# Exchange of rotary halves on VectorE instead of TensorE in an eight-core encoder layer

## The edit

The three products with the permutation and their semaphores go, and so does the permutation in `cst_a`. VectorE moves the halves itself: a shuffle that permutes the partitions within each group of 32 writes the exchanged halves into `by_sin`, and the product with the sine is then done in place there. A wait on VectorE's own earlier instructions is put in front of that product, in every call of `rotate`, those for the retention keys and queries too. TensorE keeps a wait for the copy of the projection whose bank is written next.

```diff
+EXCHANGE = [(d + HALF_A) % ROPE_DIM if d < ROPE_DIM else d for d in range(32)]
-A_PERM_A, A_FREQ_R, A_FREQ_A, A_FREQ_PRE = 0, P, P + 1, P + 2
+A_FREQ_R, A_FREQ_A, A_FREQ_PRE = 0, 1, 2
...
-            pe.wait_ge(cst_a_s, 16)
-            perm_a = cst_a[:, A_PERM_A:A_PERM_A + P]
-
-            def swap_k():
-                pe.wait_ge(raw_ak, 1)
-                mm(bank(5)[:, 0:WIN], perm_a, ak_raw[:, :], start=True, stop=True).then_inc(swap_ak, 1)
-
-            def swap_q(j):
-
-                pe.wait_ge(raw_aq, j + 1)
-                mm(bank((1, 4)[j])[:, 0:2 * QW], perm_a, aq_raw[:, 2 * j:2 * j + 2, :].rearrange("p n t -> p (n t)"),
-                   start=True, stop=True).then_inc(swap_aq, 1)
-
-            project("rq", bank(4), proj_rq, swap_k)
+            project("rq", bank(4), proj_rq)
             project("aq0", bank(6), proj_aq)
             pe.wait_ge(raw_rk, 2)
-            project("aq1", bank(7), proj_aq, lambda: swap_q(0))
-            pe.wait_ge(rot_ak, 1)
+            project("aq1", bank(7), proj_aq)
+            project("rg0", bank(5), proj_rg)
+            pe.wait_ge(raw_aq, 1)
+            project("rg1", bank(6), proj_rg)
             pe.wait_ge(raw_rq, 1)
-            project("rg0", bank(5), proj_rg, lambda: swap_q(1))
-            project("rg1", bank(6), proj_rg)
...
                 a, b = (t[:, 0:n * width].rearrange("p (n t) -> p n t", n=n) for t in (by_cos, by_sin))
+                if swapped is None:
+                    own(V.stream_shuffle(b, raw, EXCHANGE))
+                    swapped = by_sin[:, 0:n * width]
                 own(V.tensor_tensor(a, raw, c, ALU.mult))
+                settle()
                 own(V.tensor_tensor(b, swapped.rearrange("p (n t) -> p n t", n=n), s, ALU.mult))
...
             dve.wait_ge(raw_ak, 1)
-            dve.wait_ge(swap_ak, 1)
             dve.wait_ge(filled, FILLS)
-            a, b = rotate(ak_raw[:, :].unsqueeze(1), bank(5)[:, 0:WIN], trig_a, slice(0, WIN), 1)
+            a, b = rotate(ak_raw[:, :].unsqueeze(1), None, trig_a, slice(0, WIN), 1)
...
                 dve.wait_ge(raw_aq, j + 1)
-                dve.wait_ge(swap_aq, j + 1)
-                a, b = rotate(aq_raw[:, 2 * j:2 * j + 2, :], bank((1, 4)[j])[:, 0:2 * QW], trig_a, slice(Q0, WIN), 2,
+                a, b = rotate(aq_raw[:, 2 * j:2 * j + 2, :], None, trig_a, slice(Q0, WIN), 2,
                               (rot_aq, 1) if j else (rot_ak, 1))
```

More of the change, by code:

```diff
@@ L245, in build @@
         raw_rk, raw_ak, raw_rq, raw_aq = (sem("raw_" + n) for n in ("rk", "ak", "rq", "aq"))
-        swap_rk, swap_ak, swap_rq, swap_aq = (sem("swap_" + n) for n in ("rk", "ak", "rq", "aq"))
+        swap_rk, swap_rq = sem("swap_rk"), sem("swap_rq")
         rot_rk, rot_ak, rot_rq, rot_aq = (sem("rot_" + n) for n in ("rk", "ak", "rq", "aq"))
@@ L402, in _, with project @@
             last.then_inc(proj_v, 1)
-            def project(u, dst, done, between=None):
+            def project(u, dst, done):
                 wait_unit(pe, u)
@@ L409, in project @@
                     last = columns(dst[:, n * QW:(n + 1) * QW], lambda k: w[:, k, n * P:(n + 1) * P], queries)
-                    if n == 0 and between is not None:
-                        between()
                 last.then_inc(done, 1)
-            pe.wait_ge(cst_a_s, 16)
-            perm_a = cst_a[:, A_PERM_A:A_PERM_A + P]
-            def swap_k():
-                pe.wait_ge(raw_ak, 1)
-                mm(bank(5)[:, 0:WIN], perm_a, ak_raw[:, :], start=True, stop=True).then_inc(swap_ak, 1)
-            def swap_q(j):
-                pe.wait_ge(raw_aq, j + 1)
-                mm(bank((1, 4)[j])[:, 0:2 * QW], perm_a, aq_raw[:, 2 * j:2 * j + 2, :].rearrange("p n t -> p (n t)"),
-                   start=True, stop=True).then_inc(swap_aq, 1)
-            project("rq", bank(4), proj_rq, swap_k)
+            project("rq", bank(4), proj_rq)
             project("aq0", bank(6), proj_aq)
             pe.wait_ge(raw_rk, 2)
-            project("aq1", bank(7), proj_aq, lambda: swap_q(0))
-            pe.wait_ge(rot_ak, 1)
+            project("aq1", bank(7), proj_aq)
+            project("rg0", bank(5), proj_rg)
+            pe.wait_ge(raw_aq, 1)
+            project("rg1", bank(6), proj_rg)
             pe.wait_ge(raw_rq, 1)
-            project("rg0", bank(5), proj_rg, lambda: swap_q(1))
-            project("rg1", bank(6), proj_rg)
             def att_scores():
@@ L1367, in constants @@
     d = np.arange(P) % RET_QK
-    swap_a = np.arange(P) - d + np.where(d < ROPE_DIM, (d + HALF_A) % ROPE_DIM, d)
-    a[swap_a, A_PERM_A + np.arange(P)] = 1.0
     ret = 10000.0 ** -(np.arange(HALF_R, dtype=np.float32) * np.float32(1 / (HALF_R - 1))).astype(np.float64)
```

## What the kernel has to compute

```python
def rotary(t, pos, inv_freq, rot_dim):
    half = rot_dim // 2
    ang = pos.astype(jnp.float32)[:, :, None] * inv_freq
    cos, sin = jnp.cos(ang)[:, :, None, :], jnp.sin(ang)[:, :, None, :]
    t1, t2 = t[..., :half], t[..., half:rot_dim]
    return jnp.concatenate([t1 * cos - t2 * sin, t2 * cos + t1 * sin, t[..., rot_dim:]], axis=-1)

# sliding_window_sink_attention: ATT_HEAD_DIM = 64, ROPE_DIM = 16
q = rotary(q, pos, inv_freq, ROPE_DIM)
k = rotary(k, pos, inv_freq, ROPE_DIM)
```

## The kernel as it stood

| | |
|---|---|
| time, median of 3 | 262.54 us (261.66 to 283.78) |
| profiled execution: its own time | 261.24 us |
| profiled execution: span of the slowest core | 259.5 us (cores 258.2 to 259.5) |
| TensorE (PE) busy | 251.1 us, 97% of the span |
| VectorE (DVE) busy | 166.7 us, 64% |
| ScalarE (ACT) busy | 102.9 us, 40% |
| the chain that ended last: shares | PE 93%, DMA 3%, DVE 2%, ACT's queue 1% |
| granted TensorE clock, 10 to 238.8 us | 1.00 |

### Its profile

The page is one execution under the profiler, slowest core; times in us unless marked ns, Lnnn a source line. Parts: engine busy times, 40 slices in busy tenths (PEclk is TensorE's granted clock), DMA queues, the critical chain, the costliest instruction groups (busy, mean ns, idle before and its releaser), DMA issues.

```text
span 259.5 us, 5419 instructions; the slowest of 8 cores (258.2 to 259.5 us)
## 1 busy us (share of the span) xinstructions
PE 251.1 (97%) x1890; PEld 234.8 (90%) x1890; DVE 166.7 (64%) x351; ACT 102.9 (40%) x202; POOL 3.8 (1%) x15
## 2 busy tenths in 40 slices
PE   7799999999999999999999999999999999999894
PEld 7689999789999999999699999999999999997783
DVE  0089684888784462464576676778778668878613
ACT  0223120799312120412764445645644463561231
POOL 2000020000000000000000000000000000000000
PEclk9999999999999999999999999999999999999999
DMA  5999999991059609999999899999999999700002
GB/s 132 291 357 330 338 367 252 350 323 62 3 172 270 208 0 270 311 322 340 332 348 274 266 280 327 304 336 346 340 333 352 331 341 331 249 4 0 0 3 81
DMA packets 12074, 64.07 MB, mean 247 GB/s; under 512 B 1552, under 2 KB 3344, under 8 KB 4880
## 3 DMA queue, kind: packets, MB, share of 16 engines
q1 hardware_dynamic: 10512, 61.62, 73.5%
q10 hardware_dynamic: 1536, 2.10, 2.6%
HBM read 62.80 MB, written 0.52 MB: 244 GB/s over the span
## 4 chain that ended last, share of the span: by engine, by line
PE 93%; DMA 3%; DVE 2%; ACTq 1%; issue 0%; ACT 0%; DVEq 0%
PE bank L687 31%; PE bank L358 7%; PE bank L602 6%; PE bank L364 5%; PE bank L351 5%; PE bank L353 4%; PE bank L352 4%; PE bank L696 4%; PE bank L708 4%; PE bank L697 4%; DMA slot<-xw 3%; PE bank L391 2%; PE bank L754 2%; PE bank L759 1%; PE bank L755 1%; PE bank L589 1%
## 5 line engine op out<-in xcount | busy, mean ns | idle before, releaser
L687 PEld LDWEIGHTS bank<-hT,slot 128*128 128x128 f32 x704 | 82.1, 190 | 2.6 <-issue 0.6
L687 PE MATMUL bank<-hT,slot 128*128 128x130 f32 x704 | 82.7, 275 | 0.0
L1262 DVE SCALAR_TENSOR_TENSOR conv_ab<-bank,conv,conv_ab 128x128 f32<-128x128 f32 x88 | 30.8, 350 | 21.4 <-ACT conv_ab L918 16.5
L963 DVE TENSOR_TENSOR down_lo<-slot,down_hi 128x1024 fp32r<-128x1024 f32 x22 | 26.7, 1216 | 0.0
L918 ACT ACTIVATE conv_ab<-bank,conv 128x128 f32<-128x128 f32 x44 | 19.9, 452 | 15.3 <-PE bank L687 15.3
L768 ACT ACTIVATE down_hi<-slot 128x1024 fp32r<-128x1024 f32 x22 | 23.1, 1048 | 4.4 <-DMA slot<-w_units 4.4
L768 ACT ACTIVATE part<-slot 128x512 fp32r<-128x512 f32 (+1 forms) x20 | 17.4, 874 | 8.1 <-DMA slot<-lead 8.1
L963 DVE TENSOR_TENSOR part<-slot,part 128x512 fp32r<-128x512 f32 (+1 forms) x20 | 20.1, 1006 | 0.0
L696 PE MATMUL bank<-down_hi,g_hi 128*128 128x512 f32 x44 | 19.2, 436 | 0.5 <-DVE g_hi L1278 0.5
L930 ACT ACTIVATE conv_ab<-conv_ab 128x128 f32<-128x128 f32 x22 | 6.8, 310 | 31.3 <-DVE conv_ab L1262 31.3
L358 PEld LDWEIGHTS bank<-slot,slot 128*128 128x128 f32 x160 | 18.4, 191 | 0.2
(11 more groups left out here) (217 smaller groups left out, 387.0 us busy)
## 6 DMA issues: line engine op xcount, KB each, us to landing
slot<-w_units SPq DMA_DIRECT2D x49, 1024.0 KB, 12.0
slot<-x_units SPq DMA_DIRECT2D x6, 1024.0 KB, 30.9
slot<-lead SPq DMA_DIRECT2D x4, 256.0 KB, 10.2
gains<-ln SPq DMA_DIRECT2D x1, 1024.0 KB, 11.0
slot<-xw ACTq DMA_DIRECT2D x3, 256.0 KB, 9.3
slot<-lead ACTq DMA_DIRECT2D x2, 256.0 KB, 9.7
slot<-lead SPq DMA_DIRECT2D x3, 128.0 KB, 4.0
cst_b<-cst_b_in SPq DMA_DIRECT2D x1, 324.0 KB, 22.7
```

Of the source, the lines that this page charges most:

```text
L687: last = mm(dst, w[:, part, k, :], hT[:, k, :], start=k == 0, stop=k == NK - 1)
L963: return V.tensor_tensor(dst, src, hi.bitcast(fp32), ALU.subtract)
L1262: last = V.scalar_tensor_tensor(out=c, in0=u, scalar=par[:, 2 - back:3 - back], in1=c, op0=ALU.mult, op1=ALU.add)
```

## Expected

The prediction took TensorE to set the pace where the change acts: 262.54 - 1.3 = 261.2 us, with VectorE's added work off the path. It put the likeliest at 260.9 us, range 259.6 to 262.4.

## Measured

The kernel now needs 0.62% less time.

The changed kernel takes 260.11 us (median of 6 runs) and the kernel before 262.10 us (6 runs); the ratio is 0.9938, with a 95% interval of 0.9921 to 0.9955. On 262.1 us that is 1.6 us less (1.2 to 2.1); the two medians lie 2.0 us apart, inside that interval. The ratio is of fast runs alone: one run in six of each kernel was slow (283.78 and 282.37 us), and it is left out. The profiled execution took 259.97 us, its slowest core 258.2 us, the others 256.9 to 257.9 us. Between the two profiles the median span of the cores falls from 259.2 to 257.6 us, by 1.6 us too.

A forecast was written before the change was run, and what follows sets the result against it.

The forecast's parts named there:

- gapless path: TensorE at 22 to 41 us, busy without a gap; removing the three permutation products from its chain was to save 1.31 us.
- the base: Time of the kernel before from which the forecast subtracted its gain: 262.54 us.
- a date of its own: A stage with a fixed date; none seen after the first 58 us, so the 1.3 us was to last.
- VectorE's price: Three shuffles on VectorE at 0.35 us, about 0.45 with the gap, plus five waits of 0.1 us: some 1.9 us more.
- The slack: Between the last rotated query on VectorE and TensorE's scores: some 6 us, covering the shuffles even at four times the price.

## Review

### Why the prediction was right, and where it was wrong

**The main cause.** The prediction took the three products with the permutation off TensorE's gapless path and counted their 1.31 us as the gain. That is what happened. TensorE had no gap between the projections, and the products, 0.43, 0.44 and 0.44 us, stood in its list. Without them the stretch from the first query projection to the first rv product fell from 19.17 to 17.87 us on every core; with three products of the same shape put back into the changed kernel it was 19.17 us again, and the ratio to the kernel before went from 0.9938 (0.9921 to 0.9955) to 0.9989 (0.9970 to 1.0009). So 1.3 of the 1.6 us are the products' time on TensorE, as forecast. The forecast of 260.9 us lies 0.8 us above the 260.1 us measured: 0.26 us of that come from the FFN, which it did not foresee, and the rest is within what the base moved (262.5 us in three runs, 262.1 us in six) and the interval of the gain (1.2 to 2.1 us).

**It lasted to the end.** The prediction said that no later stage has a date of its own, so that a lead of TensorE is kept. The stretch from the first rv product (the projection behind the queries) to the projection in front of the FFN is 81.81 us before and after, that from the first product of the tail (the last norm and the gate) to the end 17.2 us. The FFN's weight loads waited for TensorE for 81.5 us in total before and 81.7 us after: so they moved forward along with TensorE.

**VectorE's price was right.** The prediction took 0.35 us for a shuffle and about 0.45 us with the gap to the next instruction; the trace shows 0.45 us, and the next instruction 0.34 us after its start. The Trainium skill gives about 2400 ns for a shuffle of 2048 columns of bf16 and the same mode for fp32 ("VectorE: DVE Perf Modes", the perf-mode tier table); by that an estimate for 256 columns is 0.30 us, and of this trace's two figures for fp32 the 0.34 us to the next start come near it, the recorded 0.45 us less so. The rotated queries were forecast for about 37 us and came at 37.15 us on the core shown; the scores for 43.4 us and came at 43.58 us.

**The slack was wrong.** The prediction counted some 6 us, from the last rotated query to the scores on TensorE, and concluded that shuffles at four times the price would still be covered. It was right about the change itself, whose shuffles needed far less, but the count does not hold: with each shuffle done four times the stretch from the first rv product to the projection in front of the FFN grew by 1.0 to 3.2 us, and the whole gain was lost (ratio 1.0003, 0.9977 to 1.0028). The scores did not wait, as computed, but they are not the first date that VectorE has to keep. Its list is in order, and between the last rotated query and its own next work on the scores come the retention rotations, 5 us long, so that it stood idle there for only 2.31 us on the core shown, 1.70 to 2.31 us on all. Behind that the delay runs through the softmax and ScalarE's list to a copy that TensorE waits for, which at four times the shuffles came 0.9 to 1.6 us too late. On two of the eight cores TensorE's granted clock then fell to 0.50 (1.2 instead of 2.4 GHz) for 3.4 us, after waits of 1.5 and 1.6 us, and their stretch grew by 3.1 to 3.2 us in place of 1.0 to 1.7. With each shuffle done twice this stretch kept its length (81.71 to 81.82 us), and the ratio was 0.9941 (0.9906 to 0.9977). A shuffle that waits for the one ahead came every 0.58 us, so the slack lies between three of these, 1.7 us, which stayed hidden, and nine, 5.2 us, which did not; 5.2 less the 0.9 to 1.6 us of that wait puts it near 4 us, an estimate.

**What was not foreseen: 0.26 us in the FFN.** At entries of its list that lie 128 apart VectorE comes up to 0.35 us late. In the kernel before, entry 699 is a wait in front of the gated product that the chain at the end of the FFN hangs on (421 ns from the entry ahead, 69 ns in other steps), and TensorE waited 0.47 us for the last of these products. The change made the list 8 entries longer ahead of it, another instruction became entry 699, and that wait of TensorE fell to 0.12 us on most cores. Eight idle waits alone, put into the kernel before, shortened the FFN stretch from 115.72 to 115.38 us, while the stretch with the three products stayed at 19.17 us and the one behind it at 81.81 us. That the change made this list longer by the right number of entries was luck: another number can put the late entry elsewhere. The sum is then 1.30 + 0.26 = 1.56 us, against 1.6 us (1.2 to 2.1) measured. By its total time alone the run with the idle waits does not show this (ratio 0.9992, 0.9970 to 1.0014); the stretch, 115.37 to 115.43 us on all 8 cores against 115.71 at the least before, does.

**What stays open.** One core of eight kept an FFN stretch of 116.30 us before and after, with TensorE waiting about 1 us at its end for a reason that the runs do not show. The permutation's 64 KB are no longer loaded in the first microseconds. Loading them again gave a ratio of 0.9946 (0.9913 to 0.9979), and the start of the first query projection spreads by more than a microsecond among the cores; a share of 0.2 or 0.3 us cannot be told from none.

### What to carry to other kernels

Work on an engine that is busy without a gap is worth its full time in the chain, and moving it to an engine with idle time gains that, if the whole list of the receiving engine is followed to the next wait that another engine has on it. Slack is not the distance to the one consumer of the moved result: take the idle time of the receiving engine in front of its next dependent work, and go on through the lists behind it. A stretch that the edit does not touch, compared on every core, can show a second cause that the total time cannot.

### What the runs showed of the hardware

VectorE's entries 187, 315, 443 and 699, counted with its waits, start some 0.35 us late in the kernel before, on all 8 cores, and entry 571, a wait that is long anyway, 0.09 us late. Where such an entry lands in a chain without slack is a matter of how many entries stand ahead of it, so that even idle waits moved the FFN's length by 0.34 us. The Trainium skill says that each engine's instructions are refilled in blocks of 256, and that crossing a block's end is mostly hidden ("Runtime: NRT & Kernel Launch", Instruction fetch mechanics). Here the distance is 128 entries, and the delay shows in the records.

The traces speak for a link with the loading of instructions. The profile counts packets that it calls instruction:

```profile
q14 instruction: 10, 0.08, 0.1%
```

These are packets of 8 KB, 10 in the span of the core shown. On all 8 cores of all seven kernels one of them starts 0.6 to 5.9 us behind each entry of VectorE's list that stands at such a place (59, 187, 315, 443, 571, 699), whichever instruction that is. So a load goes with every 128 entries of VectorE; how it holds the entry up is not shown.

TensorE lost more than the length of a wait: with each shuffle done four times, it waited on two cores for 1.5 and 1.6 us, ran soon after for 3.4 us at a granted clock of 0.50 (1.2 instead of 2.4 GHz), and lost another 1.4 to 1.5 us.
